# Four more slots for the weight ring, laid over four dead tiles

**Trace summary.** The page is one execution under the profiler, slowest core; times in us unless marked ns, Lnnn a source line. Parts: engine busy times, 40 slices in busy tenths (PEclk is TensorE's granted clock), DMA queues, the critical chain, the costliest instruction groups (busy, mean ns, idle before and its releaser), DMA issues.

```text
span 639.1 us, 7464 instructions; the slowest of 8 cores (632.5 to 639.1 us)
## 1 busy us (share of the span) xinstructions
PE 534.5 (84%) x2478; PEld 398.4 (62%) x2478; DVE 519.2 (81%) x618; ACT 428.3 (67%) x548; POOL 68.6 (11%) x91
## 2 busy tenths in 40 slices
PE   3899887898899898688799689998987778778876
PEld 3787675787688666467686476665654445455544
DVE  3787867677975879978689899999988878788875
ACT  4856457715353977368578778888867767677664
POOL 1298131011100300311000000000000000000000
PEclk9999998898999999889899979999999999989999
DMA  8999877444336678998799989999999999999993
GB/s 231 330 329 319 220 240 263 132 136 147 123 133 190 227 209 276 321 350 261 227 270 322 345 280 330 347 317 333 346 313 342 345 306 347 339 318 342 324 328 135
DMA packets 50214, 175.72 MB, mean 275 GB/s; under 512 B 5472, under 2 KB 8064, under 8 KB 50176
## 3 DMA queue, kind: packets, MB, share of 16 engines
q1 hardware_dynamic: 49120, 172.38, 82.3%
q10 hardware_dynamic: 1056, 2.86, 2.1%
HBM read 174.94 MB, written 0.28 MB: 274 GB/s over the span
## 4 chain that ended last, share of the span: by engine, by line
DMA 43%; PE 25%; DVE 19%; ACT 7%; issue 5%; POOL 1%; ACTq 0%; SPq 0%; DVEq 0%
DMA landing<-in_weights 27%; DMA late_landing<-in_weights 12%; DVE ring L806 9%; PE main L1144 5%; PE main L1145 4%; PE main L1146 4%; ACT w_hi L516 4%; DMA buf<-gate_rows 2%; PE main L1150 2%; DVE gdn_k L978 1%; PE main L1151 1%; DMA landing<-in_w_kv 1%; PE side L1411 1%; PE side L1402 1%; DVE h_hi L806 1%
## 5 line engine op out<-in xcount | busy, mean ns | idle before, releaser
L806 DVE TENSOR_TENSOR ring<-landing,w_hi 128x1024 fp32r<-128x1024 f32 x247 | 307.6, 1271 | 70.7 <-ACT w_hi L516 69.5
L516 ACT ACTIVATE w_hi<-landing 128x1024 fp32r<-128x1024 f32 x247 | 254.2, 1054 | 54.2 <-DMA landing<-in_weights 31.4
L1150 PE MATMUL side<-w_hi,h_own 128*128 128x512 f32 x256 | 113.1, 442 | 29.6 <-DVE ring L806 12.6
L1144 PE MATMUL main<-w_hi,h_hi 128*128 128x512 f32 (+1 forms) x224 | 91.6, 409 | 23.1 <-DVE ring L804 11.7
L1150 PEld LDWEIGHTS side<-w_hi,h_own 128*128 128x128 f32 x256 | 49.5, 193 | 74.2 <-DVE ring L806 35.2
L1150 PE MATMUL main<-w_hi,mix 128*128 128x512 f32 x192 | 82.8, 431 | 7.3 <-DVE ring L806 3.7
L516 ACT ACTIVATE w_hi<-late_landing 128x1024 fp32r<-128x1024 f32 x73 | 75.1, 1054 | 18.3 <-DMA late_landing<-in_weights 16.4
L1146 PE MATMUL main<-w_hi,h_lo 128*128 128x512 f32 (+1 forms) x224 | 86.5, 386 | 0.0
L1145 PE MATMUL main<-ring,h_hi 128*128 128x512 f32 (+1 forms) x224 | 86.4, 386 | 0.0
L1151 PE MATMUL side<-ring,h_own 128*128 128x512 f32 x170 | 68.5, 403 | 0.0
L1144 PEld LDWEIGHTS main<-w_hi,h_hi 128*128 128x128 f32 x224 | 44.0, 196 | 35.2 <-issue 14.0
(11 more groups left out here) (259 smaller groups left out, 658.0 us busy)
## 6 DMA issues: line engine op xcount, KB each, us to landing
landing<-in_weights SPq DMA_DIRECT2D x247, 512.0 KB, 11.9
late_landing<-in_weights SPq DMA_DIRECT2D x73, 512.0 KB, 12.3
landing<-in_w_kv SPq DMA_DIRECT2D x8, 272.0 KB, 10.1
buf<-in_x_t SPq DMA_DIRECT2D x4, 512.0 KB, 10.0
buf<-gate_rows ACTq DMA_DIRECT2D x4, 512.0 KB, 7.7
x_sb<-in_x_own_t ACTq DMA_DIRECT2D x1, 512.0 KB, 8.6
out<-buf SPq DMA_DIRECT2D x2, 128.0 KB, 1.7
band<-in_mask ACTq DMA_DIRECT2D x1, 128.0 KB, 6.9
```

What stands on the lines that cost most here:

```text
L516: act.activation(high(c), raw(c), ACT.Copy).then_inc(hi_ready, 1)
L806: dve.tensor_tensor(low(c), raw(c), high(c).bitcast(F32), ALU.subtract).then_inc(lo_ready, 1)
L1144: pe.matmul(o, hi, w_h, start=k == 0, stop=False)
L1150: pe.matmul(tiles(bank, CT), left, w_h, start=first, stop=False)
```

**Starting point.**

| | before |
|---|---|
| time, median of 3 runs | 645.96 us |
| profiled execution: its own time | 641.19 us |
| profiled execution: span of the slowest core | 639.1 us |
| TensorE matmul busy | 534.5 us (84%) |
| VectorE busy | 519.2 us (81%) |
| ScalarE busy | 428.3 us (67%) |
| GpSimd busy | 68.6 us (11%) |
| read from HBM over the span | 174.94 MB |
| chain that ended last | DMA 43%, TensorE 25%, VectorE 19%, ScalarE 7% |
| weight chunk, issue to landing | 11.9 us (`landing`), 12.3 us (`late_landing`) |

**Computes.**

```python
def hybrid_layer(x, ...):
    h = rms_norm(x, norm1_g)
    proj = jnp.einsum('bsd,de->bse', h, w_in)
    (cb, cc, cx, aq, ak, av, gq, gk, gv, gz, gb, ga) = jnp.split(proj, split_points, axis=-1)
    yc = rms_norm(short_conv_mixer(cb, cc, cx, conv_w), conv_out_g)          # 4 groups
    ya = rms_norm(sliding_window_attention(aq, ak, av, q_norm_g, k_norm_g, attn_sinks), attn_out_g)
    q_d, k_d, v_d = jnp.split(silu(causal_depthwise_conv(concat([gq, gk, gv]), gdn_conv_w)), 3, axis=-1)
    o = gated_delta_rule(q_d, k_d, v_d, gb, ga, gdn_A_log, gdn_dt_bias)      # 8 heads of 128
    yg = rms_norm(o, gdn_norm_g) * silu(gz)
    mix = jnp.concatenate([yc, ya, yg], axis=-1)
    x = x + jnp.einsum('bse,ed->bsd', mix, w_out)
    h2 = rms_norm(x, norm2_g)
    hid = jnp.square(jax.nn.relu(jnp.einsum('bsd,df->bsf', h2, w_up)))       # 8192 wide
    return x + jnp.einsum('bsf,fd->bsd', hid, w_down)
```

**Modification.** The ring that begins at chunk 85 has 29 slots in place of 25. The four new ones are a stretch of memory (`spare_landing` for the raw chunk, `spare` for the remainder) over which these tiles are now laid side by side: `gdn_k0` (keys of the first DeltaNet half), `gdn_v` (values), `buf0` (decay rows) and attention's `att_q`, `att_k` and `vals`. Before chunk 110, the first to use them, SyncE waits for the last readers of these tiles. Three views used later in the MLP stage (`x1_sq`, `x1_gained`, `down_sb`) move to other buffers.

```diff
@@ -61,8 +61,8 @@
     MT = S // P
     KT = D // P
     CPB = KT // KPC
-    RINGS = [(0, 17), (85, 25)]
-    RING = RINGS[0][1]
+    RINGS = [(0, 17), (85, 29)]
+    RING, SPARE = RINGS[0][1], 4
     HI, FLYING = 5, 8
 
     TAIL_END = 10 * (D // P // KPC)
@@ -159,31 +159,37 @@
         h_lo = sb("h_lo", [P, KT, S], F32R)
         h_own = sb("h_own", [P, KT, 2 * OWN], F32R)
         mix = sb("mix", [P, KT, 2 * OWN], F32R)
-        gdn_k = [sb(f"gdn_k{b}", [P, CT, S]) for b in range(2)]
+        with nc.sbuf_tensor("spare_landing", [P, SPARE, KPC, NB], F32) as spare_landing:
+            pass
+        with nc.sbuf_tensor("spare", [P, SPARE, KPC, NB], F32R) as spare:
+            pass
+        gdn_k = [sb("gdn_k0", [P, CT, S])]
         gdn_v = sb("gdn_v", [P, CT, S])
+        buf = [sb("buf0", [P, 2 * NB])]
+        att_q = sb("att_q", [P, CT, OWN])
+        att_k = sb("att_k", [P, KV * S])
+        vals = sb("vals", [P, MT, KV * DA])
+        gdn_k += [sb("gdn_k1", [P, CT, S])]
         gdn_q = [sb(f"gdn_q{b}", [P, CT, OWN]) for b in range(2)]
         q_sq = [sb(f"q_sq{b}", [P, OW]) for b in range(2)]
         own_sq = sb("own_sq", [P, OW])
-        att_q = sb("att_q", [P, CT, OWN])
-        att_k = sb("att_k", [P, KV * S])
-        vals = sb("vals", [P, MT, KV * DA])
         tok = sb("tok", [P, MT, NB])
         fm_a = sb("fm_a", [P, CT, P])
         fm_b = sb("fm_b", [P, CT, OWN])
-        buf = [sb(f"buf{i}", [P, 2 * NB]) for i in range(4)]
+        buf += [sb(f"buf{i}", [P, 2 * NB]) for i in range(1, 4)]
 
         buf += [x_sb[:, i // 2, (i % 2) * 2 * NB:(i % 2 + 1) * 2 * NB] for i in range(4)]
         half = [sb(f"half{i}", [P, NB]) for i in range(6)]
 
         x_own = x_sb[:, 0, 0:KT * OWN].rearrange("p (k t) -> p k t", k=KT)
         y_sb2 = x_sb[:, 1, :].rearrange("p (n c) -> p n c", n=NCB)
-        x1_sq = gdn_k[0][:].rearrange("p c s -> p (c s)").rearrange("p (k t) -> p k t", k=KT)
-        x1_gained = gdn_v[:].rearrange("p c s -> p (c s)").rearrange("p (k t) -> p k t", k=KT)
+        x1_sq = buf[1][:].rearrange("p (k t) -> p k t", k=KT)
+        x1_gained = buf[2][:].rearrange("p (k t) -> p k t", k=KT)
         x1 = gdn_k[1][:].rearrange("p c s -> p (c s)").rearrange("p (k t) -> p k t", k=KT)
         h2 = h_own
         hid = mix[:, 0:2 * CT].rearrange("p (b c) t -> p b c t", b=2)
         hid_full = fm_a[:].rearrange("p c t -> p (c t)").rearrange("p (b c t) -> p b c t", b=2, c=CT)
-        down_sb = buf[0][:].rearrange("p (n c) -> p n c", n=NHB)
+        down_sb = buf[3][:].rearrange("p (n c) -> p n c", n=NHB)
         out_sb = buf[1][:, 0:NHB * OW].rearrange("p (k t) -> p k t", k=NHB * CT)
 
         ident = sb("ident", [P, P])
@@ -361,6 +367,8 @@
             i = slot(c) - RING
             if i < 0:
                 return ring[:, slot(c)].rearrange("p j (t c) -> p (j t) c", c=P)
+            if i >= 2 * CT:
+                return spare[:, i - 2 * CT].rearrange("p j (t c) -> p (j t) c", c=P)
             t = (h_hi, h_lo)[i // CT]
             return t[:, (i % CT) * CT:(i % CT + 1) * CT].rearrange("p k (t c) -> p (k t) c", c=P)
 
@@ -370,7 +378,7 @@
         def raw(c):
 
             i = slot(c) - RING
-            t = landing[:, slot(c)] if i < 0 else late_landing[:, i]
+            t = landing[:, slot(c)] if i < 0 else late_landing[:, i] if i < 2 * CT else spare_landing[:, i - 2 * CT]
             if c < CPB:
                 return t[:, :, 0:KVW + BA]
             return t.rearrange("p j (t c) -> p (j t) c", c=P)
@@ -395,6 +403,13 @@
                 if slot_free(c) > 0:
 
                     sp.wait_ge(chunk_done, slot_free(c))
+                if c == RINGS[1][0] + RING + 2 * CT:
+
+                    sp.wait_ge(gdn_ktok, 1)
+                    sp.wait_ge(gdn_vT, 2)
+                    sp.wait_ge(gdn_AT, 2)
+                    sp.wait_ge(gdn_QKT, 2)
+                    sp.wait_ge(att_o, 2)
                 if c < CPB:
                     sp.dma_start(raw(c), w_kv[c].rearrange("p (j n) -> p j n", j=KPC)).then_inc(
                         raw_loaded[c % FLYING], 16)
```

**Estimate beforehand.** Compute with a full ring was taken to bound the kernel until about 378.5 us, then weight transfers to the end. Four more chunks of run-ahead, 6.3 us, taken as 6 us off 645.96, gave 640.0 us (637.5 to 643.5).

**After the run.** Change in run time: -0.93%.

| | before | after |
|---|---|---|
| time, median | 646.34 us (6 runs, 645.81 to 649.79) | 642.31 us (6 runs, 639.64 to 654.39) |
| ratio | 1 | 0.9907, 95% interval 0.9883 to 0.9932 |
| profiled execution, own time | 641.19 us | 641.87 us |
| span of its slowest core | 639.1 us (core 1) | 639.8 us (core 4) |
| chain that ended last | DMA 43%, TensorE 25%, VectorE 19% | DMA 41%, TensorE 23%, VectorE 20% |

The ratio stands for 6.0 us less (4.4 to 7.6). It leaves out runs in which one die was slower than the other, two of the six after (649.30 and 654.39 us), which pull the plain median up; the other four lie between 639.64 and 642.74 us.

What follows compares the result with a forecast made beforehand.

Steps and rivals of the forecast that it cites:

- Four chunks at 1.58 us are 6.3 us: At the last full-ring stop the DMA queue is 29 chunks ahead, not 25: four 0.524 MB chunks at 332 GB/s, 6.3 us.
- The end is the last stop on a full ring, plus the remaining bytes: From 378.5 us weight transfers alone set the pace, at 331 to 332 GB/s; the last real gap is 370 to 375 us.
- The idle time of about 9.6 us is enough to fetch them in: DMA idle time, 8.0 us in 280 to 320 and 1.6 us in 360 to 400, fits all four extra chunks.
- Compute catches up in ample time: VectorE, full in 400 to 440 us, later gains some 0.25 us a chunk over 100 and more chunks, recovering 6.3 us.
- The new waits cost nothing: Five new waits before the first spare slot cost nothing, as the tiles sharing its memory die at about 255 us.
- The rival, a longer hold at TensorE's low clock and a backlog that outlasts the gain (the end near 649 us): Extra run-ahead collides with the compute pile at 370 to 440 us, ending near 649 us; slower was given 0.04.

**Why the prediction was right, and where it was loose.**

The forecast was 640.0 us (637.5 to 643.5) from 645.96. Measured were 642.31 us as a plain median, and the ratio 0.9907, which is 6.0 us less, the size that was forecast.

**Main cause.** The gain is run-ahead: the number of chunks that the DMA queue has issued beyond those that TensorE has used. From about 380 us to the end the kernel is limited by the stream of weights at some 331 GB/s, and before that by compute, which now and then leaves the stream standing on a full ring. The end is the last such stop plus the bytes still to come, so what counts is how many chunks the queue is ahead at that stop. The change makes it 29 in place of 25. With the 29 slots kept but the run-ahead held at 25, the kernel took 645.19 us, ratio 0.9999 to the kernel before: all of the gain is run-ahead, and none of it, within 1.2 us, is layout.

**"Four chunks at 1.58 us are 6.3 us."** Measured 6.0 us (4.4 to 7.6); and in the other direction, with the run-ahead cut to 21, 5.4 us more than before (3.6 to 7.1). In the profiled executions the cores had read 2.1 MB more from 250 to 395 us than before, which is 4.0 chunks, and 2.1 MB less with run-ahead 21. The reduction of the second norm, which each core does once near 365 us, came at the same time in all these kernels within 1.7 us. From it to the end the cores took 268.5 us after against 271.7 before, only 3.2 us less, and 265.7 in the kernel whose run-ahead is 29 up to chunk 239 and 21 from there on: single executions size the gain within some 3 us, the timed runs more closely. The term was sized right within what can be measured. The Trainium skill (HBM Reference, Specifications (TRN2)) puts a core's share, with both cores of a pair streaming, at about 358 GB/s; an estimate from that page would be 4 x 1.464 = 5.9 us. The traces agree with the page's order of size and not with its figure: from 480 to 600 us each core read 329 to 336 GB/s in all seven profiled executions, at a mean DMA share of 1.00, so the measured rate and its 1.58 us a chunk stand.

**"The end is the last stop on a full ring, plus the remaining bytes."** Right in what it gives, but the forecast held the stop where it was, and it can move. Transfers take over for good 11 to 20 us after that reduction on the eight cores before; after the change, 13 to 15 us after it on four cores and 22 to 25 us on the other four. On core 4 after it is 22.5 us, with 243.8 us left to the end, and on core 1 before 11.1 us, with 260.6 us left: 11.4 us later and 16.8 us less to come, which is 5.4 us gained. The sum came out all the same.

**"The idle time of about 9.6 us is enough to fetch them in."** Right, and it is a condition of its own. In 285 to 325 us the cores read 305 GB/s on average after, against 246 before, 2.4 MB or 4.5 chunks more. The mean DMA share rose from 0.77 to 0.94, so 6.7 us of idle time were used. The 9.6 us were read from one core and left out 320 to 360 us, which had 0.8 us more; neither matters here. With the deeper ring allowed only from chunk 155 on, when that stretch is over, the kernel gained only 1.5 us (0.2 to 2.9). With it allowed only up to chunk 154, the stretch was filled, the bytes were given back between 325 and 395 us (285 GB/s on average, where the kernel before read 318), and the kernel took 645.22 us, no gain.

**"Compute catches up in ample time."** Right. VectorE was full for another 40 us (39.86 of 40 us busy in 440 to 480, where before it was full in 400 to 440 and 36.79 us busy in 440 to 480), then eased to 34.26 of 40. A run-ahead of 29 up to chunk 239 and only 21 from chunk 240 on cost nothing that can be measured: ratio 0.9927 to the kernel before.

**"The new waits cost nothing."** Right, though the time was read loosely: the tiles that share the new slots' memory were said to die at about 255 us, well before the first new slot is wanted. On core 4 after the change the last reader ended at 262.03 us and the first transfer that needs the memory was issued at 264.29. In the kernel before, on core 1, that reader ran from 256.2 to 256.6 us. The margin after the change is 2.3 us on core 4 and 1.3 to 3.1 us over the eight cores. It was enough here, and it is small.

**The rival, a longer hold at TensorE's low clock and a backlog that outlasts the gain (the end near 649 us),** did not come: TensorE's granted clock on core 4 was 1.00 from 400 to 480 us, 0.91 to 0.96 in the stretches of 40 us from there to 600 us, and VectorE had eased by 520 us.

**What to carry to other kernels.**

In this kernel, where compute limits first and the transfers limit last, each slot more in the ring was worth about one transfer time (6.0 us for four slots). Three things had to hold: there is idle DMA time to fill the slots in, the depth is still there at the last stop on a full ring, and compute can work off the larger backlog before the end. Once compute has caught up, the ring does not need the extra slots; using their memory for something else was not tried. Two profiled executions are better compared from a landmark that the change does not move than by their whole spans: here the spans said +0.7 us and the time from the second norm's reduction to the end said -3 us, while the timed runs said -6. The bytes read by the time at which the limit changes said +4.0 chunks, which at 1.58 us is the 6 us.

**What the runs showed of the hardware.**

- In three profiles two cores of one die were granted a low TensorE clock from 395 us on. Their weight stream was no slower for it, and whether their end came later differed. In the profile of the kernel with 29 chunks of run-ahead up to chunk 154, cores 0 and 1 were granted 0.79 of the full 2.4 GHz on average from 395 to 480 us and 0.87 from 480 to 600 us. On core 0 TensorE was busy 81.96 of 85 us and the DMA share was 0.99 at 329 and 334 GB/s. From the second norm's reduction to the end the two took 271.5 and 271.8 us, where cores 2 to 7 took 271.9 to 274.8. In the profile with run-ahead 25, cores 2 and 3 had 0.80 and 0.85 to 0.88 in the same stretches, the same 331 and 332 GB/s, and took 275.5 and 275.7 us, where the other six took 271.3 to 272.5. In the profile with run-ahead 21, cores 0 and 1 had 0.78 and 0.80, then 0.88 and 0.85, read 330 to 333 GB/s, and took 279.8 and 282.8 us, where the other six took 277.8 to 281.7. What makes the difference between them was not tried.
- In the one profiled execution after, all cores read 329 to 332 GB/s from 480 to 600 us, where the one before has 333 to 336, with a DMA share of 1.00 in both. Over the 120 us that is 1.3% or about 1.6 us, about half of what is missing between the 3.2 us gained from the second norm's reduction to the end and the 6.0 us of the timed runs. The other five kernels read 331 to 335 GB/s there, among them the one with 29 slots and run-ahead 25, which took as long as the kernel before. Whether the rate belongs to the execution or to the kernel was not tried.
